# Which weight chunks stay resident and which pass through two slots, in a two-layer decoder kernel

### What does this kernel compute?

```python
def hybrid_layer(x, ...):
    h = rmsnorm(x, g_mix)
    z = h @ w_in                       # 1024 x 4096: pooled | q | k | v | gate logits
    branch_a = pool_mixer(p, w_pool, pool_scale)
    branch_b = moba_attention(q, k, v) @ w_attn_up
    gates = sigmoid(gl)
    x = x + (gates[..., :D] * branch_a + gates[..., D:] * branch_b) @ w_out
    return x + peer_ffn(rmsnorm(x, g_ffn), w_peer_q, peer_keys, peer_u, peer_v)

def peer_ffn(x, w_q, sub_keys, u, v):
    q = (x @ w_q).reshape(T, 8, 2, 128)             # 8 heads, two half queries
    s = einsum('thpd,pkd->thpk', q, sub_keys)       # 128 scores per half
    # top 16 of each half, top 16 of their sums -> 16 of 16384 experts per head
    act = gelu(einsum('thkd,td->thk', u[eid], x))
    return einsum('thkd,thk->td', v[eid], g * act)  # 128 expert rows per token
```

### What was edited?

The twelve held chunks were 16 to 27 (attention's output, output projection, queries 0 to 5). Now they are 12 to 23 (the last four gates, attention's output, output projection, queries 0 and 1), and queries 2 to 7 (24 to 29) go through the two slots in all windows. In window 0, chunks 0 to 11 use the ring buffers where 0 to 15 did. The third and later slot loads of window 0 (queries 4 to 7) are issued after the keys and values of window 1. The number of loads, 96, is the same: 56 into slots, 24 held, 16 into the ring.

```diff
-HELD_CHUNKS = range(C_UP, C_UP + HELD)
+HELD_FROM = C_GATE + 4
+HELD_CHUNKS = range(HELD_FROM, HELD_FROM + HELD)
 SLOT_CHUNKS = [c for c in range(CHUNKS) if c not in HELD_CHUNKS]
-EARLY = C_UP
+EARLY = HELD_FROM
...
-                        if w != 1 or c not in NEXT_CHUNKS:
+                        if (w != 1 or c not in NEXT_CHUNKS) and (w or slot_turns.get((w, c), 0) < W_SLOTS):
                             chunk(w, c)
...
                         sp.dma_start(tok[:, :], spread).then_inc(gain_spread, 16)
+                        for n in range(W_SLOTS, len(slot_order)):
+                            if slot_order[n][0] == 0:
+                                chunk(*slot_order[n])
```

More of the change, by code:

```diff
@@ L437, in weights @@
                 if c in HELD_CHUNKS:
-                    pe.wait_ge(held_landed[c - C_UP], 16 * (layer + 1))
-                    return split(held[:, c - C_UP, :])
+                    pe.wait_ge(held_landed[c - HELD_FROM], 16 * (layer + 1))
+                    return split(held[:, c - HELD_FROM, :])
                 if early(w, c):
@@ L1395, in chunk @@
                             sp.wait_ge(*freed[w - 1, c])
-                        dst, landed = held[:, c - C_UP, :], held_landed[c - C_UP]
+                        dst, landed = held[:, c - HELD_FROM, :], held_landed[c - HELD_FROM]
                     elif early(w, c):
```

### What did one profiled run look like?

The page is one execution under the profiler, slowest core; times in us unless marked ns, Lnnn a source line. Parts: engine busy times, 40 slices in busy tenths (PEclk is TensorE's granted clock), DMA queues, the critical chain, the costliest instruction groups (busy, mean ns, idle before and its releaser), DMA issues.

```text
span 1546.7 us, 18716 instructions
## 1 busy us (share of the span) xinstructions
PE 1274.5 (82%) x5582; PEld 783.1 (51%) x5582; DVE 1136.4 (73%) x2598; ACT 913.0 (59%) x3311; POOL 661.5 (43%) x520
## 2 busy tenths in 40 slices
PE   8999898876998788756688978797878987788886
PEld 8986566542554465533355546564545532232322
DVE  2159998877888769536788886976778777777555
ACT  2226566567667446434676664655676666666776
POOL 0014344455445333323544542334654555554554
PEclk9999999988899899987799999999989999999999
DMA  9989999999999999999999999999999999999998
GB/s 393 400 335 405 408 413 426 426 427 427 424 421 404 426 427 426 426 426 427 426 414 424 402 427 427 421 426 426 423 426 405 426 427 428 426 427 426 427 411 328
DMA packets 90317, 643.51 MB, mean 416 GB/s; under 512 B 10040, under 2 KB 10600, under 8 KB 12904
## 3 DMA queue, kind: packets, MB, share of 16 engines
q0 software_dynamic: 74304, 536.90, 83.1%
q1 hardware_dynamic: 15588, 105.18, 16.3%
q10 hardware_dynamic: 324, 0.23, 0.0%
HBM read 641.23 MB, written 1.05 MB: 415 GB/s over the span
## 4 chain that ended last, share of the span: by engine, by line
DMA 42%; PE 27%; DVE 17%; ACT 6%; issue 5%; POOL 2%; DVEq 0%; POOLq 0%; ACTq 0%
DMA ring<-in_uv,expert 41%; PE ybank L691 15%; PE bank L486 8%; DVE ring L1208 6%; DVE xs L1221 3%; POOL ring L1372 2%; ACT diag L910 2%; ACT wgt L900 1%; DMA wring<-in_chunks 1%; PE bank L632 1%; ACT th L898 1%; PE bank L621 1%; PE bank L464 1%; DVE si L945 1%; DVE buf L939 1%
## 5 line engine op out<-in xcount | busy, mean ns | idle before, releaser
L1372 POOL DMA_INDIRECT ring<-in_uv,expert x508 | 651.4, 1282 | 867.7 <-PE ybank L691 528.0
L691 PE MATMUL ybank<-ring,diag 128*128 128x512 f32 x1528 | 785.1, 646 | 248.2 <-ACT diag L910 247.2
L1208 DVE SCALAR_TENSOR_TENSOR ring<-ring,tok 128x1024 f32<-128x1024 f32 x512 | 624.3, 1224 | 299.4 <-DMA ring<-in_uv,expert 295.1
L691 PEld LDWEIGHTS ybank<-ring,diag 128*128 128x128 f32 x1528 | 278.9, 199 | 627.4 <-ACT diag L910 403.8
L892 ACT ACTIVATE sq<-dots 128x1 f32<-128x1 f32 x512 | 102.5, 200 | 490.1 <-DVE ring L1208 488.7
L900 ACT ACTIVATE wgt<-th,half_p 128x1 f32<-128x1 f32 x512 | 198.1, 387 | 17.1
L486 PEld LDWEIGHTS bank<-hT,wring 128*128 128x128 f32 x1536 | 185.5, 198 | 34.5 <-issue 30.1
L486 PE MATMUL bank<-hT,wring 128*128 128x128 f32 x1536 | 186.6, 281 | 8.1 <-DMA wring<-in_chunks 7.8
L1221 DVE SCALAR_TENSOR_TENSOR xs<-ring,wgt,xs 128x1024 f32<-128x1024 f32 x128 | 164.0, 1281 | 5.3 <-ACT wgt L900 3.7
L910 ACT ACTIVATE diag<-cst,wgt 128x128 f32<-128x128 f32 x384 | 154.2, 402 | 12.4
L898 ACT ACTIVATE th<-arg,dots 128x1 f32<-128x1 f32 x512 | 150.8, 295 | 16.6
(11 more groups left out here) (143 smaller groups left out, 790.3 us busy)
## 6 DMA issues: line engine op xcount, KB each, us to landing
wring<-in_chunks SPq DMA_DIRECT2D x52, 1024.0 KB, 9.4
held<-in_chunks SPq DMA_DIRECT2D x24, 1024.0 KB, 24.8
ring<-in_chunks SPq DMA_DIRECT2D x20, 1024.0 KB, 12.3
ring<-in_uv,expert POOLq DMA_INDIRECT x508, 11.5
xs<-in_x SPq DMA_DIRECT2D x2, 512.0 KB, 4.4
wpool<-in_w_pool SPq DMA_DIRECT2D x2, 512.0 KB, 13.3
trunk_out<-buf SPq DMA_DIRECT2D x4, 256.0 KB, 4.9
ring<-in_pool_scale SPq DMA_DIRECT2D x1, 512.0 KB, 14.8
```

The lines of the kernel that those rows point to most:

```text
L691: ins = pe.matmul(ybank[m][:, :], diag[:, nth % DIAGS, :], ring[:, (2 * t + r) % RING, D + m * BANK:D + (m + 1) * BANK], start=(nth == ten ...
L1208: dve.scalar_tensor_tensor(out=ring[:, g % RING, 0:D], in0=ring[:, g % RING, 0:D], scalar=1.0, in1=tok[:, :], op0=ALU.mult, op1=ALU.mult, ...
L1372: pool.indirect_dma_start(ring[:, g % RING, :], None, uv, bass.IndirectOffsetOnAxis(ap=expert[:, at:at + 1], axis=0)).then_inc(row_landed[ ...
```

### How long did it take before?

| what | before |
|---|---|
| time, median of three (range) | 1549.62 us (1547.36 to 1549.95) |
| the profiled execution, and its span | 1548.52 us, 1546.7 us |
| moved by DMA; mean rate; gathers' share of it | 643.51 MB; 416 GB/s; 536.90 MB |
| busy share of the span: TensorE, VectorE, ScalarE | 82%, 73%, 59% |
| DMA engines, busy share in most slices | 99% |
| rate in the first five of 40 slices (38.7 us each) | 393, 400, 335, 405, 408 GB/s |
| highest rate in any of the 40 slices | 428 GB/s |
| chain that ended last | DMA 42%, TensorE 27%, VectorE 17% |
| loads into slots, held, ring (1 MB each) | 52, 24, 20 |

### What happened to the run time?

Run time went up by 0.62%.

| what | before | after |
|---|---|---|
| time, median (range), 4 runs each | 1549.26 us (1547.36 to 1549.95) | 1558.64 us (1557.49 to 1558.96) |
| span of the profiled execution | 1546.7 us | 1555.7 us |
| moved by DMA, mean rate | 643.51 MB, 416 GB/s | 643.51 MB, 414 GB/s |
| first gather issued | 100.77 us | 101.54 us |

The change makes the kernel slower: the ratio is 1.0062, with a 95% interval of 1.0050 to 1.0074, or 9.4 us between the medians. The bytes moved are the same.

A forecast was written before the change was run, and what follows sets the result against it. The prediction took DMA to bound nearly the whole span, at about 425 GB/s. It summed 1549.6 + 9.9 (four loads into the stream) - 2.4 (absorbed) + 2 (windows 1 and 3) = 1559.1 us, predicting 1559 us, between 1552 and 1565 us.

The forecast's parts named there:

- DMA bounds the kernel and the bytes stay the same: Nearly the whole span: DMA bounds at about 425 GB/s; only idle DMA time and the place of bytes move the end.
- Four chunks leave the time ahead of the first gather: Start of window 0: loads of queries 4 to 7, 4.19 MB, move into the stream; first gather no earlier.
- Inside the stream they cost 9.9 us, less 2.4 us where the rate falls short: Stream: 4.19 MB at 425 GB/s costs 9.9 us; 180 to 200 us has room for 1.04 MB, 2.4 us.
- The slots add little themselves: Queries of window 0: query 4's load has from 131.6 to 143.5 us, 12 us for 1 MB.
- loses perhaps 2 us in windows 1 and 3 together: Windows 1 and 3: four gates' loads move to the queries' ticks; gates' ticks near TensorE's limit lose perhaps 2 us.
- the sum of 1559.1 us: Whole kernel: 1549.6 + 9.9 - 2.4 + 2 = 1559.1 us.
- Its term for the four loads: Queries 4 to 7 of window 0: 9.9 us in the stream, 2.4 us of it absorbed.
- The strongest way to the other side: Windows 1 and 3: spread loads fill DMA's short stretches, outweigh the start, end near 1546 us; chance of faster 0.05.

### Why was the prediction right, and where a step of it missed?

The main cause of the 9.4 us is this. The weights of queries 4 to 7 of the first window, 4.19 MB, used to be loaded before the first expert gather, when DMA has nothing else to do. Now they are loaded between the gathers, where DMA moves 425 GB/s and sets the pace. Deferring these four loads alone, with the held set as it was, took 1557.95 us against 1549.83 us (ratio 1.0049, 1.0030 to 1.0068, or 7.6 us).

- DMA bounds the kernel and the bytes stay the same, so only idle DMA time and the place of the bytes count: right. Both kernels move 643.51 MB. After 120 us the fullest stretches of 40 us ran at 427 to 428 GB/s in both kernels, and none ran faster. By the Trainium skill, "DMA: Bandwidth & Descriptors", section "Specifications", the fabric ceiling is 435 GB/s. The traces of this case agree: 428 GB/s is the highest rate in any of the 40 slices of either kernel.
- Four chunks leave the time ahead of the first gather, and the first gather comes no earlier: right. It came at 101.54 us instead of 100.77 us, and DMA moved 0 GB/s from 88 to 96 us instead of 421. That the place decides was shown by leaving loads out: four fewer ahead of the first gather changed nothing (ratio 0.9995, 0.9984 to 1.0005), while the four deferred ones left out of the changed kernel brought it from 1.0062 to 1.0009 of the time before, 8.2 us.
- Inside the stream they cost 9.9 us, less 2.4 us where the rate falls short, from 180 to 200 us: right, and close in size. From 160 to 200 us the rates rose from 422 and 373 to 426 and 427 GB/s, which is 1.16 MB or 2.7 us absorbed. That leaves 7.2 us, and the deferral alone measured 7.6 us, with an interval of 4.6 to 10.5 us.
- The slots add little themselves: right. In the queries of window 0 TensorE never waited for a slot's load. Over the span, its matmuls waited 6.3 us for the slots' loads after the change and 7.8 us before it.
- With DMA full both at the gates and at the queries, moving four loads from the gates' ticks to the queries' ticks loses perhaps 2 us in windows 1 and 3 together: this step missed. Its sum left out what is paid back, and window 3's part cost nothing. The thinning is real in both windows: from 280 to 320 us the rate fell from 427 to 397 GB/s (1.20 MB, 2.8 us), and from 1040 to 1080 us from 426 to 392 GB/s. But DMA was not quite full in the queries' ticks before, and the loads moved there filled the room: from 400 to 480 us the rates rose from 420 and 418 to 427 GB/s (0.64 MB, 1.5 us), from 1160 to 1200 us from 406 to 427 GB/s. With the new held set in layer 1 alone, which has window 3's share of this, the time didn't change (ratio 0.9993, 0.9983 to 1.0002).

Before:

```profile
280.00:320.00 40.00, 33.58 (x166) 21.13 (x164) 31.85 (x58) 23.21 (x87) 18.40 (x14) 0.91 1.01 427
...
400.00:440.00 40.00, 36.79 (x148) 22.00 (x146) 34.75 (x87) 25.98 (x97) 19.71 (x17) 0.96 1.01 420
440.00:480.00 40.00, 35.66 (x153) 21.61 (x154) 38.03 (x95) 26.98 (x106) 20.00 (x15) 0.96 1.01 418
```

After:

```profile
280.00:320.00 40.00, 34.46 (x200) 23.39 (x200) 36.25 (x66) 24.33 (x93) 23.68 (x17) 1.00 0.99 397
...
400.00:440.00 40.00, 31.82 (x125) 18.46 (x124) 31.14 (x81) 24.84 (x93) 16.82 (x15) 0.92 1.01 427
440.00:480.00 40.00, 35.60 (x147) 21.59 (x148) 32.23 (x74) 23.29 (x89) 16.87 (x14) 0.91 1.01 427
```

Window 1's share isn't settled. One pair of traces can't size it: against 427 GB/s, and over all seven kernels traced, the four with the old set in layer 0 left 0.64 to 1.36 MB unused from 400 to 480 us, and the three with the new set lost 1.08 to 1.52 MB from 280 to 320 us. From 280 to 560 us the unused room adds up to 1.32 to 1.76 MB with the old set and 1.64 to 2.00 MB with the new one, ranges that overlap. The times leave it open too: of two kernels with 4.19 MB left out, the one with the new held set in both layers took 1551.82 us and the one with the old set 1548.98 us, but their intervals against the kernel before overlap (0.9999 to 1.0018 and 0.9984 to 1.0005).

So it is in part luck that the sum of 1559.1 us came within 0.5 us of the 1558.64 us measured. Its term for the four loads is borne out, while its 2 us for windows 1 and 3 meet a remainder of about the same size (9.6 us less the 7.6 us of the deferral alone) that the intervals do not tell from nothing.

A reason for the thin stretch can be read in the traces. No experiment tried it by itself, but the stretch from 280 to 320 us is thin in all three kernels with the new set in layer 0 (389 to 400 GB/s) and in none of the four with the old one (426 and 427 GB/s). SyncE's queue before, from 200 to 320 us:

```profile
209.16 80.34 SPq L1407 DMA_DIRECT2D wring<-in_chunks  x10
```

and after:

```profile
204.92 54.19 SPq L1408 DMA_DIRECT2D wring<-in_chunks  x7
```

Before, slot loads go out until 289.50 us, the last two of them for queries 6 and 7, into the slots that the last gates free. After, the last four gates read held chunks, so the slots take queries 2 and 3 early, and the last of these loads goes out at 259.11 us. The next has to wait until query 2 of window 1 has run:

```profile
414.75 0.33 SPq L1408 DMA_DIRECT2D wring<-in_chunks  x1
```

The gathers don't fill the gap at once. Each waits until TensorE or VectorE has added an earlier row and so freed a ring buffer, and both engines are near full there. Two stretches and a part of the GpSimd timeline in them, changed kernel:

```profile
296.00:304.00 8.00, 8.00 (x59) 6.81 (x59) 7.86 (x18) 5.39 (x20) 4.69 (x3) 1.00 1.00 385
304.00:312.00 8.00, 7.62 (x19) 3.20 (x18) 7.28 (x13) 6.44 (x27) 5.32 (x4) 1.00 0.93 353
```

```profile
299.75 1.68 POOL L1373 DMA_INDIRECT ring<-in_uv,expert  x1 [2.73 <-DVE xs L1222]
...
305.73 1.68 POOL L1373 DMA_INDIRECT ring<-in_uv,expert  x1 [2.00 <-PE ybank L692]
...
309.16 2.00 POOL L1373 DMA_INDIRECT ring<-in_uv,expert  x1 [0.34 <-PE ybank L692]
```

TensorE is busy for 8.00 and 7.62 us of 8, VectorE for 7.86 and 7.28, and the gathers shown are released by the adds of either. That no slot load goes out is not enough for a thin stretch: from 320 to 400 us none goes out either, TensorE is busy for only 61 us of 80, and the rate is 427 and 426 GB/s.

The strongest way to the other side, that the spread of the loads fills DMA's short stretches and outweighs the start, named a gain that exists, 1.5 to 3.2 us in window 1 by the traces. It is about as large as the loss at the gates there, and less than half of the loss at the start (7.6 us).

### What carries over to other kernels?

In a kernel that DMA bounds, an equal count of loads is not an equal cost: a load is free where DMA has nothing else to do and costs its bytes over the full rate where it has. So before choosing what stays resident, see how many bytes the time ahead of the first dependent transfer can take, and put there what a buffer can hold. Here, chunks that had buffers of their own ahead of the first gather were put through two slots instead, and that gave the room away.

Where loads are moved from one phase to another in the steady part, look at the rate of both phases: in this kernel the phase that lost them fell short where other engines were full, and the phase that gained them repaid what it had free.

### What did the runs show of the hardware?

At the start of the programs, the small load of constants that TensorE waits for first landed between 4.77 and 5.36 us in the traces, though all these kernels begin with the same instructions, and the first gather moved with it and with the first chunks, between 100.69 and 101.54 us. Differences of half a microsecond in the first gather can thus come without any effect of an edit.

A thin DMA stretch doesn't show in the busy share: from 280 to 320 us the changed kernel's DMA share was 0.99 at 397 GB/s, the kernel before had 1.01 at 427 GB/s. The rate tells of 7% less, the share of 2%.
